# Squares of x moved from ScalarE to Pool, from the second column group on, in a hybrid decoder layer on eight cores

## Chip, cores and metric

The kernel runs on the 8 cores of one Trainium2 chip, each core on its own tokens and without messages between them. The time is that of the slowest core, in microseconds (us); three runs of the kernel before are shown below. The profile is of one execution on its slowest core, core 6, and its times count from the first instruction of that core.

## What is computed

One decoder layer: a normed input goes through one combined projection, whose parts feed a gated linear recurrence and a differential attention; then come an output projection, a gated feed-forward part and gated per-layer inputs. The change touches the first norm only. Cut to what leads there:

```python
def _rmsnorm(x, g, eps=1e-6):
    xf = x.astype(jnp.float32)
    y = xf * lax.rsqrt(jnp.mean(xf * xf, axis=-1, keepdims=True) + eps)
    return (y * g.astype(jnp.float32)).astype(x.dtype)

h = _rmsnorm(x, lw['norm_pre_mix'])
u = h @ lw['w_in']
xl, gl, q, k, v = jnp.split(u, SPLITS, axis=-1)
# xl: causal convolution, two gates, recurrence; k: rotary embedding; q, k, v: attention
```

## The kernel before

Each core holds 2050 columns (tokens), transposed: model dimension on partitions, 8 blocks of 128. In the first stage, `project`, they go by in five groups of 410 columns, numbered 0 to 4. For every group TensorE runs jobs of 24 matmuls (`projection`, L834), each job one block of 128 outputs: a float32 product made of three passes over a high and a low part (`products`, L163, matmuls on L167). Groups 0 to 3 have 12 jobs: 4 for xl, 4 for k, 4 for v. After jobs 2 to 5 comes a pair of gate products (`gate`, L818, matmuls on L825), which need the convolved xl of VectorE (`convolve`, L653) and free gate banks from ScalarE. After job 6 comes the norm sum of the next group (`norm_sum`, L814, matmul on L816), which needs the squares of its x summed down to 128x410.

The engines have fixed programs, written out in order, with semaphores between them. What touches the change:

- SP (`project_sync`, L414) issues all loads. x of groups 0 and 1 is loaded at the start, in four quarters of 820 columns per partition (two of the eight blocks, L424), in turn with the kept weights. x of a later group g + 2 goes out in group g + 1's time, after the rotated k of group g has been stored (wait at L456) and group g's jobs are done.
- ScalarE (`project_scalar`, L522): `square` (L526, instruction on L531) squares four quarters of x into `squares`, each after a wait for its quarter. It is called for group 0 at the start, and for group g + 1 behind the gates of j = 3 in group g (L602). Around it ScalarE takes results out of PSUM (`evacuate`), applies the gate functions (`gates`, L562), splits weights in group 0 (`split_hi`, L260), takes the root of the norm sum (`std`, L533) and makes the high part of the normed x (`hi_quarter`).
- Pool (`project_gpsimd`, L499): `sums(g)` waits for the four squares, adds the upper half of the blocks to the lower (128x1640), then again (128x820), both on L505, and the last two into `rstd` (128x410, L508). After the sums of group 1, Pool makes the low parts of kept weights 7 to 11 (`split_lo_pool`, L278, on L281), for which TensorE waits in group 0. Then come the sums of groups 2 to 4.
- VectorE (`project_vector`, L636): at the start the normed x of group 0, weight splits (L276) and a run of small steps on constants (L729 to L763), then by group the convolution (L656 to L660), `head` (L675 to L677), the normed x of the next group (L645, L651), the recurrence (`states`, L686 to L692) and the rotation of k (`rotate`, L703 to L705), after which SP may load the next x.

Squares and x of a group share memory with the high and low part of the normed x of the group two before.

Of the kernel before, what the change touches and what calls it, by code (L numbers as in the profile page):

```python
# [19 lines left out]
ALU = mybir.AluOpType  # L20
# [14 lines left out]
LAST = GROUPS - 1  # L35
# [54 lines left out]
QS = KD // 4  # L90
# [86 lines left out]
def build(nc, io):  # L177
    with ExitStack() as stack:
# [112 lines left out]
        for b in range(2):  # L291
            if b == 1:
# [30 lines left out]

        v_out = [sem(f"v_stored_{n}") for n in range(HEADS)]
        stages = [project(nc, io, sem, S, small, ones, ident, sp8, half_sp, neg_half_sp, half_b, eps, nlam, sub08, k_new, v_new, h_last, h_both,
                conv_both, hs, rope, room, hT, squares, x, k_f, kk, v_f, mask, q_raw, q_swap, q_cos, gl, qq, q8, idx, loaded, stored, keys_split, v_out, load_kept, load_chunk, split_hi, split_lo, split_lo_pool, lo_ready, blocks,
                w_lo, job_done, own_done, evacuated, own_taken, gl_used, k_of_last)]
# [33 lines left out]
def project(nc, io, sem, S, small, ones, ident, sp8, half_sp, neg_half_sp, half_b, eps, nlam, sub08, k_new, v_new, h_last, h_both,  # L361
# [22 lines left out]
    with ExitStack() as ctx:  # L384
# [5 lines left out]
        x_in = [[sem(f"x_in_{b}_{q}") for q in range(4)] for b in range(2)]  # L390
# [2 lines left out]
        const_ready, set_up = sem("derived_constants"), sem("constants_set")  # L393
        sq_ready, sum_ready, ss_done, std_ready = sem("squares_ready"), sem("square_sums_ready"), sem("norm_sums_done"), sem("std_ready")
        h_ready, h_hi, h_lo = sem("normed_f32"), sem("normed_hi"), sem("normed_split")
        halved = sem("squares_halved")
        xc_ready, gates_done, gates_used, decay_ready = sem("convolved_ready"), sem("gates_done"), sem("gates_taken"), sem("decay_ready")
        quot_ready, root_ready, lru_done = sem("quotients_ready"), sem("roots_ready"), sem("states_done")
        swapped, sin_ready, k_ready = sem("k_swapped"), sem("k_sine_ready"), sem("k_rotated")
# [99 lines left out]
        def project_gpsimd(pool):  # L499
            def sums(g):  # L500

                pool.wait_ge(sq_ready, 4 * g + 4)
                a = squares[g % 2]
                for n, half in enumerate((KD // 2, KD // 4)):
                    nc.gpsimd.tensor_tensor(a[:, 0:half], a[:, 0:half], a[:, half:2 * half], ALU.add).then_inc(halved, 1)  # L505
                    pool.wait_ge(halved, 2 * (g - 1) + n + 1)
                pool.wait_ge(h_ready, 4 * g)
                nc.gpsimd.tensor_tensor(sum_sq[:], a[:, 0], a[:, 1], ALU.add).then_inc(sum_ready, 1)  # L508

            sums(1)  # L510
            for n in range(POOL_LO, N_KEPT):
                split_lo_pool(pool, n)
            for g in range(2, GROUPS):
                sums(g)
            pool.wait_ge(job_done, N_KEPT * LAST)
            pool.memset(q_swap[:], 0.0).then_inc(q_set, 1)

            pool.wait_ge(own_taken, N_OWN)
            pool.wait_ge(lru_done, GROUPS)
            nc.gpsimd.tensor_tensor(hs[:, :, OWN_AT:], hs[:, :, OWN_AT:], gl[:], ALU.mult).then_inc(gl_used, 1)  # L520

        def project_scalar(act):  # L522
# [3 lines left out]
            def square(g):  # L526
                b = g % 2
                for q in range(4):
                    k = slice(QS * q, QS * q + QS)
                    act.wait_ge(x_in[b][q], 16 * (g // 2 + 1))  # L530
                    A.activation(squares[b][:, k], x[b][:, k], ACT.Square).then_inc(sq_ready, 1)  # L531

            def std(g):  # L533

                act.wait_ge(ss_done, g + 1)
                link(A.activation(rstd[:], norm_ps[:, 0:G], ACT.Ln, bias=eps[:, 0:1], scale=1.0 / D))
                A.activation(rstd[:], rstd[:], ACT.Exp, scale=-0.5).then_inc(std_ready, 1)  # L537

            def hi_quarter(g, q):
                act.wait_ge(h_ready, 4 * g + q + 1)  # L540
                k = slice(QS * q, QS * q + QS)
                A.activation(hT[g % 2][:, 0, k], x[g % 2][:, k], ACT.Copy).then_inc(h_hi, 1)

            def evacuate(g, j):
                n = N_KEPT * g + j
                act.wait_ge(job_done, n + 1)
                bank = acc[n % 4][:, 0:G]
                if j < LC:
                    wait_if_any(act, xc_ready, LC * (g - 1) + j + 1)
                    A.activation(xpad[:, j, TAPS - 1:], bank, ACT.Copy).then_inc(evacuated, 1)  # L550
                elif j < LC + HEADS:
                    if j == LC:
                        wait_if_any(act, k_out, 16 * g)
                    A.activation(k_raw[:, j - LC], bank, ACT.Copy).then_inc(evacuated, 1)
                else:
                    h = j - LC - HEADS
                    wait_if_any(act, v_out[h], 16 * g)
                    if g == LAST:
                        A.activation(v_new[:, h:h + 1], bank[:, SAMPLE:SAMPLE + 1], ACT.Copy)
                    A.activation(v_stage[:, h], bank, ACT.Copy).then_inc(evacuated, 1)  # L560

            def gates(g, c):  # L562
                act.wait_ge(gates_done, LC * g + c + 1)
                wait_if_any(act, lru_done, g)
                wait_if_any(act, decay_ready, LC * g + c)
                for h, (own, other) in enumerate(((slice(0, HD), slice(HD, P)), (slice(HD, P), slice(0, HD)))):
                    A.activation(hs[own, c], gate_ps[h][other, 0:G], ACT.Tanh, bias=half_b[own, LC + c:LC + c + 1], scale=0.5)
                    ins = A.activation(r_tanh[own], gate_ps[h][own, 0:G], ACT.Tanh, bias=half_b[own, c:c + 1], scale=0.5)  # L568
                link(ins)
                A.nop().then_inc(gates_used, 1)  # L570
                A.activation(quot[:, c], r_tanh[:], ACT.Tanh, bias=half_sp[:, c:c + 1], scale=half_sp[:, c:c + 1])
                A.activation(decay[:, c], r_tanh[:], ACT.Exp, bias=neg_half_sp[:, c:c + 1], scale=neg_half_sp[:, c:c + 1]).then_inc(decay_ready, 1)

            def roots(g):
                act.wait_ge(quot_ready, LC * (g + 1))
                A.activation(quot[:], quot[:], ACT.Sqrt, scale=0.25).then_inc(root_ready, 1)
# [16 lines left out]
            for g in range(GROUPS):  # L593
                for j in range(N_KEPT):
                    if g == 0 and j + 2 < N_KEPT:
                        split_hi(act, j + 2)
                    evacuate(g, j)
                    if 2 <= j < 2 + LC:
                        if g == 0 and j == 2:
                            act.wait_ge(const_ready, 1)  # L600
                        gates(g, j - 2)
                    if j == 3 and g < LAST:  # L602
                        square(g + 1)
                    if j == 6 and g < LAST:
                        std(g + 1)
                    if j in (7, 8) and g < LAST:
                        hi_quarter(g + 1, 2 * j - 14)
                        hi_quarter(g + 1, 2 * j - 13)
                    if j == 8 and g < LAST or j == 7 and g == LAST:
                        roots(g)  # L610
                    if g == LAST and 4 <= j < 4 + SLOTS:
                        split_hi(act, N_KEPT + j - 4)
                    if g == LAST and j == 7:
                        break
# [11 lines left out]
            for h in range(HEADS):  # L626
# [4 lines left out]
                if h < 2:  # L631
                    act.wait_ge(keys_in[h], 16)
                    k = slice(HALF_KEYS * h, HALF_KEYS * h + HALF_KEYS)
# [177 lines left out]
        def project_tensor(pe):  # L811
# [48 lines left out]
            for j in range(LC + HEADS, N_KEPT):  # L860
                pe.wait_ge(own_taken, N_OWN - 3 + j - LC - HEADS)
                projection(LAST, j)
    return project_sync, project_gpsimd, project_scalar, project_vector, project_tensor


# [913 lines left out]
```

## Time and profile before

| | |
|---|---|
| time, median of 3 runs | 775.53 us (775.5 to 776.83) |
| the profiled execution | 778.56 us |
| its span on core 6, the slowest | 776.5 us (cores: 762.3 to 776.5) |
| projection stage | about the first 355 us of the span |
| Pool in the span | 43 instructions, 77.9 us |

Times in the rows below are starts and durations in us on that core unless another core is named. "Idle before" in square brackets is the time for which the engine stood still before the row, and what ended it. Rows of one operation in a run are merged (x4). PE is TensorE, DVE VectorE, ACT ScalarE, SPq the queue of SP.

### The profile page before, as it was taken

Reading aid. Unit: us, or ns where it says so; the run is one execution under the profiler, and the core shown is the slowest. Engines: PE = TensorE matmul, PEld = TensorE weight load, DVE = VectorE, ACT = ScalarE, POOL = GpSimd, SP = SyncE. Lnnn points to the kernel's source line nnn. Section 1 sums busy time; section 2 is a strip of 40 time slices with the busy share of each in tenths; the row PEclk is TensorE's granted clock in tenths of the full one; section 3 lists DMA queues with packets and bytes.
Section 4 is the critical chain, followed back from the end, with each engine's and each line's share of the span. In section 5 each row is a group of like instructions: output and inputs, shape, how many; then the busy total and the mean of one; then the engine's idle time right before and its main releaser. Section 6 shows DMA issues by size and latency. Waiting matters only on the chain.

```text
span 776.5 us, 11307 instructions; the slowest of 8 cores (762.3 to 776.5 us)
## 1 busy us (share of the span) xinstructions
PE 696.6 (90%) x4540; PEld 642.7 (83%) x4540; DVE 479.8 (62%) x695; ACT 422.9 (54%) x638; POOL 77.9 (10%) x43
## 2 busy tenths in 40 slices
PE   3999999999999999894587999987999999999992
PEld 1878888988998999893366689976999999999891
DVE  3879974864954955842466583367566665544764
ACT  5598268358359347512386675534544444544462
POOL 0035103003003000014121200002000000000200
PEclk9999999999999999998589998999999999999996
DMA  8900391290290251499821131151555555555321
GB/s 236 303 8 1 44 188 56 62 144 2 43 164 1 45 77 55 142 134 238 231 82 41 70 136 52 35 173 42 190 179 186 191 172 186 186 190 177 124 82 55
DMA packets 32932, 91.67 MB, mean 118 GB/s; under 512 B 4656, under 2 KB 14128, under 8 KB 31856
## 3 DMA queue, kind: packets, MB, share of 16 engines
q1 hardware_dynamic: 32240, 88.85, 43.5%
q0 software_dynamic: 640, 2.10, 1.0%
q8 instruction: 36, 0.59, 0.3%
q14 instruction: 16, 0.13, 0.1%
HBM read 79.23 MB, written 10.53 MB: 116 GB/s over the span
## 4 chain that ended last, share of the span: by engine, by line
PE 61%; DVE 15%; DMA 10%; ACT 8%; issue 2%; SPq 2%; POOL 1%; POOLq 0%; ACTq 0%; DVEq 0%
PE acc L167 20%; PE scores_ps L167 19%; PE turned L167 10%; DMA x<-x 6%; PE out_ps L1233 4%; DMA keys<-scratch_kT 3%; PE scores_ps L1202 3%; PE turned L1212 2%; DVE states L689 2%; DVE x L645 1%; DVE weights L276 1%; PE gates L825 1%; DVE normed L651 1%; DMA weights_raw<-weights 1%; ACT recurrence_gate L568 1%
## 5 line engine op out<-in xcount | busy, mean ns | idle before, releaser
L167 PEld LDWEIGHTS acc<-normed,weights_kept 128*128 128x128 f32 x960 | 178.1, 189 | 15.5 <-issue 5.6
L167 PE MATMUL acc<-normed,weights_kept 128*128 128x410 f32 x960 | 187.0, 353 | 3.3 <-POOL weights_kept L281 3.1
L276 DVE TENSOR_TENSOR weights<-weights_raw,weights 128x1024 fp32r<-128x1024 f32 x92 | 112.5, 1225 | 105.4 <-ACT weights L270 104.4
L270 ACT ACTIVATE weights<-weights_raw 128x1024 fp32r<-128x1024 f32 x92 | 97.2, 1057 | 70.3 <-PE scores_ps L167 42.6
L167 PE MATMUL acc<-normed,weights 128*128 128x410 f32 (+1 forms) x672 | 119.6, 338 | 8.9 <-DVE normed L651 5.9
L167 PEld LDWEIGHTS acc<-normed,weights 128*128 128x128 f32 x672 | 115.4, 194 | 14.6 <-issue 7.1
L167 PE MATMUL scores_ps<-normed_own,weights 128*128 128x258 f32 x768 | 93.2, 282 | 0.0
L167 PEld LDWEIGHTS scores_ps<-normed_own,weights 128*128 128x128 f32 x768 | 92.5, 189 | 0.0
L167 PE MATMUL turned<-normed_own,weights 128*128 128x258 f32 x480 | 60.6, 283 | 5.1 <-POOL normed_own L1419 3.1
L167 PEld LDWEIGHTS turned<-normed_own,weights 128*128 128x128 f32 x480 | 58.4, 189 | 7.2 <-issue 3.3
L1084 DVE CUSTOM_DVE_ANT_0 scores<-scores_ps,mask 128x1024 f32<-128x1024 f32 x32 | 37.9, 1222 | 40.4 <-PE scores_ps L1202 28.4
L1202 PE MATMUL scores_ps<-keys_split,queries 64*128 64x512 f32 x192 | 32.6, 481 | 19.9 <-DVE chunk_maxima L1084 14.0
L167 PE MATMUL scores_ps<-feed_forward,weights 128*128 128x258 f32 x396 | 47.8, 282 | 0.0
L167 PEld LDWEIGHTS scores_ps<-feed_forward,weights 128*128 128x128 f32 x396 | 47.6, 189 | 0.0
L1202 PEld LDWEIGHTS scores_ps<-keys_split,queries 64*128 64x128 f32 x192 | 20.7, 224 | 28.0 <-issue 12.6
L505 POOL TENSOR_TENSOR squares<-squares 128x1640 f32<-128x1640 f32 (+1 forms) x8 | 23.5, 2932 | 190.1 <-ACT squares L531 189.8
L979 ACT ACTIVATE scores<-scores,minus_maximum 128x2048 f32<-128x2048 f32 x16 | 32.0, 2000 | 16.6 <-DVE minus_maximum L1092 16.6
L658 DVE SCALAR_TENSOR_TENSOR convolved<-xl_behind_its_past,small_constants,convolved 128x410 f32<-128x410 f32 x60 | 38.8, 646 | 2.1
L550 ACT ACTIVATE xl_behind_its_past<-acc 128x410 f32<-128x410 f32 x20 | 10.2, 512 | 51.4 <-PE acc L167 51.2
L1233 PEld LDWEIGHTS out_ps<-values,weights_T 128*128 128x128 f32 x256 | 33.7, 212 | 3.4 <-issue 2.9
L1233 PE MATMUL out_ps<-values,weights_T 128*128 128x128 f32 x256 | 36.1, 299 | 0.2 <-ACT weights_T L986 0.2
L645 DVE SCALAR_TENSOR_TENSOR x<-x,small_constants,rstd 128x410 f32<-128x410 f32 x40 | 25.0, 694 | 16.9 <-ACT rstd L537 16.8
(241 smaller groups left out, 882.3 us busy)
## 6 DMA issues: line engine op xcount, KB each, us to landing
weights_raw<-weights SPq DMA_DIRECT2D x92, 512.0 KB, 3.5
x<-x SPq DMA_DIRECT2D x20, 410.0 KB, 15.0
weights_kept_raw<-weights SPq DMA_DIRECT2D x12, 512.0 KB, 15.0
scratch_vT<-v_columns SPq DMA_DIRECT2D x20, 205.0 KB, 7.9
scratch_kT<-k_columns SPq DMA_DIRECT2D x5, 820.0 KB, 13.2
keys<-scratch_kT SPq DMA_DIRECT2D x3, 1024.0 KB, 7.3
values_T<-scratch_vT SPq DMA_DIRECT2D x3, 1024.0 KB, 5.1
rope_tables<-rope SPq DMA_DIRECT2D x5, 410.0 KB, 14.7
```

What stands on the lines that cost most here:

```text
L167: ins = nc.tensor.matmul(out, lhs(k, a), rhs(k, b), start=first and k == 0 and i == 0, stop=last and k == n - 1 and i == 2)
L270: nc.scalar.activation(kept_slot(n)[:, 0], raw[n % RAWS][:], ACT.Copy).then_inc(w_hi, 1)
L276: nc.vector.tensor_tensor(w[:, 1], whole, w[:, 0].bitcast(F32), ALU.subtract).then_inc(w_lo, 1)
L505: nc.gpsimd.tensor_tensor(a[:, 0:half], a[:, 0:half], a[:, half:2 * half], ALU.add).then_inc(halved, 1)
L645: ins = V.scalar_tensor_tensor(x[g % 2][:, k], x[g % 2][:, k], gain[:, k:k + 1], rstd[:], ALU.mult, ALU.mult)
L658: link(V.scalar_tensor_tensor(y, xpad[:, c, j:j + G], conv_w[:, c, j:j + 1], y, ALU.mult, ALU.add))
L689: ins = V.tensor_tensor_scan(hs[:, c, 0:n], decay[:, c, 0:n], hs[:, c, 0:n], h_last[:, c:c + 1], ALU.mult, ALU.add)
L979: A.activation(prob[u % 2][:, c], prob[u % 2][:, c], ACT.Exp, bias=nm[:, u % 2, c:c + 1], scale=QSCALE, accum_out=ls[:, u % 2, c:c + 1]).t ...
L1084: V.tensor_tensor_reduce(out=prob[u % 2][:, c, k], in0=s_ps[c][:], in1=mask[:, u % TILES, k], scale=1.0, scalar=-BIG, op0=ALU.add, op1=ALU ...
L1202: ins = T.matmul(s_ps[c][:, 512 * n:512 * n + 512], qq[rows, a, h, t * P:t * P + P], kk[rows, b, half * 1024 + 512 * n:half * 1024 + 512 * ...
L1212: ins = T.transpose(wt_ps[n % 2][:, j * P:j * P + P], src[:, (4 * key[2] + j) * P:(4 * key[2] + j + 1) * P], ident[:])
L1233: ins = T.matmul(o_ps, wT[:, part, j * P:j * P + P], vv[:, t], start=t == 0, stop=t == KEYS - 1)
```

## The change

Pool's `sums(g)` gets four multiplications ahead of its additions, one for each quarter of x, each behind a wait for that quarter; they count up a new semaphore, `squared`, on which Pool itself waits before it adds. The call of `square(g + 1)` in ScalarE's loop is dropped, so that ScalarE squares only group 0. VectorE, TensorE and SP have the same programs.

```diff
-        halved = sem("squares_halved")
+        halved, squared = sem("squares_halved"), sem("squares_by_pool")
@@ def sums(g)
-                pool.wait_ge(sq_ready, 4 * g + 4)
                 a = squares[g % 2]
+                for q in range(4):
+                    k = slice(QS * q, QS * q + QS)
+                    pool.wait_ge(x_in[g % 2][q], 16 * (g // 2 + 1))
+                    nc.gpsimd.tensor_tensor(a[:, k], x[g % 2][:, k], x[g % 2][:, k], ALU.mult).then_inc(squared, 1)
+                pool.wait_ge(squared, 4 * g)
                 for n, half in enumerate((KD // 2, KD // 4)):
                     nc.gpsimd.tensor_tensor(a[:, 0:half], a[:, 0:half], a[:, half:2 * half], ALU.add).then_inc(halved, 1)
@@ in the loop of project_scalar
-                    if j == 3 and g < LAST:
-                        square(g + 1)
```

## Rows read from the trace of the kernel before

**Rows 1.** The page: busy time, share of the span, instructions of each engine.

```profile
PE 696.6 (90%) x4540; PEld 642.7 (83%) x4540; DVE 479.8 (62%) x695; ACT 422.9 (54%) x638; POOL 77.9 (10%) x43
```

**Rows 2.** Timeline of PE: start, duration, line, operation, count, idle before.

```profile
36.75 0.96 PE L825 MATMUL gates<-convolved,gate_weights 64*128 64x410 f32 x4 [1.29 <-DVEq L670]
...
88.74 13.67 PE L167 MATMUL acc<-normed,weights 128*128 128x410 f32 x72
...
120.77 0.96 PE L825 MATMUL gates<-convolved,gate_weights 64*128 64x410 f32 x4 [1.56 <-ACTq L570]
...
126.28 0.85 PE L816 MATMUL norm_sums<-rstd,ones 128*128 128x410 f32 x2
...
185.99 0.85 PE L816 MATMUL norm_sums<-rstd,ones 128*128 128x410 f32 x2
...
245.13 0.85 PE L816 MATMUL norm_sums<-rstd,ones 128*128 128x410 f32 x2
```

**Rows 3.** SP's issues of x (timeline), and landing times of line 424.

```profile
14.01 5.75 SPq L424 DMA_DIRECT2D x<-x  x4
...
98.87 2.68 SPq L424 DMA_DIRECT2D x<-x  x4
...
155.19 2.81 SPq L424 DMA_DIRECT2D x<-x  x4
...
DMA to landing us min/median/max: 3.3/15.0/18.9
```

**Rows 4.** Timeline of Pool: sums and first weight split of group 0; last sum.

```profile
51.60 6.59 POOL L505 TENSOR_TENSOR squares<-squares 128x1640 f32<-128x1640 f32 x2 [51.16 <-ACT squares L531]
58.28 1.14 POOL L508 TENSOR_TENSOR rstd<-squares 128x410 f32<-128x410 f32 x1
59.37 2.73 POOL L281 TENSOR_TENSOR weights_kept<-weights_kept_raw,weights_kept 128x1024 fp32r<-128x1024 f32 x1
...
123.43 1.14 POOL L508 TENSOR_TENSOR rstd<-squares 128x410 f32<-128x410 f32 x1
```

**Rows 5.** Line 505: durations in ns (min/median/max), first and last start, forms.

```profile
L505 POOL TENSOR_TENSOR squares<-squares x8: 1940/3246/3736, 51.6 to 240.3; 128x1640 f32<-128x1640 f32 x4, 128x820 f32<-128x820 f32 x4
```

**Rows 6.** Timeline of DVE at the start; small steps: first and last of 18.

```profile
29.40 1.22 DVE L276 TENSOR_TENSOR weights<-weights_kept_raw,weights 128x1024 fp32r<-128x1024 f32 x1 [2.40 <-ACT weights L263]
30.54 0.17 DVE L741 RECIPROCAL softplus<-softplus_steps 128x4 f32<-128x4 f32 x1
...
33.67 0.23 DVE L763 TENSOR_SCALAR page_rows<-page_rows,small_constants 128x4 int32<-128x4 int32 x1
...
34.34 2.01 DVE L658 SCALAR_TENSOR_TENSOR convolved<-xl_behind_its_past,small_constants,convolved 128x410 f32<-128x410 f32 x3
```

**Rows 7.** Timeline of DVE beside Pool: first and last of four, then one alone.

```profile
52.50 3.88 DVE L276 TENSOR_TENSOR weights_kept<-weights_kept_raw,weights_kept 128x1024 fp32r<-128x1024 f32 x1 [3.87 <-ACT weights_kept L263]
...
59.89 2.65 DVE L677 SCALAR_TENSOR_TENSOR quotient<-decay_squared,quotient 128x410 f32<-128x410 f32 x1
62.69 0.58 DVE L675 SCALAR_TENSOR_TENSOR states<-states,convolved 128x410 f32<-128x410 f32 x1
```

**Rows 8.** Timeline of ACT: squares in groups 0 and 1.

```profile
48.32 3.20 ACT L531 ACTIVATE squares<-x 128x820 f32<-128x820 f32 x4
...
113.61 3.97 ACT L531 ACTIVATE squares<-x 128x820 f32<-128x820 f32 x4 [0.76 <-DMA x<-x]
```

**Rows 9.** Core 0: PE timeline; a window: busy times, PEclk (1.00: 2.4 GHz), DMA.

```profile
20.17 16.29 PE L167 MATMUL acc<-normed,weights 128*128 128x410 f32 x72 [6.60 <-DVE normed L651]
...
20.17:26.00 5.83, 5.83 (x18) 5.52 (x19) 5.80 (x8) 2.73 (x3) 0.00 (x0) 0.52 0.96 306
```

**Rows 10.** Later stages, timelines: a multiplication on Pool; a split on Pool beside DVE.

```profile
337.25 2.42 POOL L520 TENSOR_TENSOR states<-states,recurrence_gelu 128x1032 f32<-128x1032 f32 x1 [67.67 <-ACT recurrence_gelu L623]
...
414.00 2.40 POOL L955 TENSOR_TENSOR keys_split<-keys,keys_split 128x1024 fp32r<-128x1024 f32 x1 [7.50 <-ACT keys_split L975]
...
415.37 1.23 DVE L1084 CUSTOM_DVE_ANT_0 scores<-scores_ps,mask 128x1024 f32<-128x1024 f32 x1 [2.20 <-PE scores_ps L1202]
```

## The prediction

> **What bounds the kernel now.** I read the table of busy times first: TensorE is busy 90% of the span, the other engines far less [rows 1]. So a change on ScalarE and Pool counts only where TensorE waits. I then read TensorE's own timeline over the projection (the first 355 us) at the places where it stands still or could [rows 2]. Between two norm sums of an undisturbed group it needs 245.13 - 185.99 = 59.14 us, and the stretch before took 59.71. So from the second group on it is nearly saturated; what is left are short waits for ScalarE, as the 1.56 us at 120.77. Those come from the squares: ScalarE, in order, waits with them for x, and the next group's gates stand behind them. In group 1 its four squares spread over 3.97 us instead of 3.20, because x was still landing [rows 8]. Group 0 is looser: from its first gate at 36.75 to the start of group 1 at 88.74 TensorE takes 51.99 us for nine jobs, four gates and a norm sum. A job and its gate (120.77 to 126.28 is such a pair) take 5.5 us, a job alone 4.6, so that is four times 5.5 and five times 4.6: 45 us of work and 7 us of waits. In front of that gate, too, TensorE waits 1.29 us, for VectorE's convolution.
>
> The last view is Pool against VectorE. Pool's additions come at 51.6 to 59.4 in group 0, and in the same microseconds VectorE's steps grow: the split at 52.50 takes 3.88 us instead of 1.23 [rows 6, 7], a step of 0.58 us becomes 2.65 at 59.89 [rows 7]. Four steps of VectorE, 3.0 us of work (1.23 + 3 x 0.58), end at 62.54 only, half a microsecond after Pool's fourth instruction (59.37 + 2.73 = 62.10) [rows 4, 7]. So while Pool's instructions follow one another, VectorE gets about one step through after each.
>
> **The change part by part.** *Removed:* four ScalarE squares in each of groups 0 to 3, 3.2 us each time and up to 3.97 with the wait [rows 8], and with them Pool's wait for ScalarE. *Added:* sixteen Pool multiplications of 128x820, four per group, each waiting for one quarter of x. None is in the trace. A Pool addition of 128x820 takes 1.94 us at the least, one of 128x1640 3.74 [rows 5]; a multiplication of 128x1032 took 2.42 [rows 10], which by length is 1.92 for 820 columns. I take 1.94. One group's Pool work is then 4 x 1.94 + 3.74 + 1.94 + 1.14 (the last addition [rows 4]) = 14.6 us where it was 6.8. No DMA and no queue entry moves on SP. Behind Pool's new waits for x stand, in group 0, its five splits of kept weights, for which TensorE waits; the sums ahead of them now end before ScalarE supplies the first of these weights (Pool began it at 59.37 [rows 4]), so none gets later. In the later groups nothing but the next sums stands behind.
>
> *Start-up, the largest term.* The second group's x is issued at 14.01 and x lands 15.0 us after issue (median) [rows 3], so at 29.0. Before, Pool did nothing until ScalarE came to its squares at 48.3. Now it starts at 29.0 and runs seven instructions end to end, 14.6 us. Just then VectorE is the one that TensorE waits for: the split at 29.40, eighteen small steps from 30.54 to 33.8, then the first convolution, whose three long steps end at 36.35, and the gate 0.4 later [rows 6, 2]. Seven of the eighteen small steps and all three long ones read two tensors of SBUF, as do all the steps that were held in rows 7. With one held step let through after each of Pool's instructions: the split after the first (1.03 us), six small ones (0.15 each) after the others, and Pool ends at 29.0 + 14.6 + 1.9 = 45.4 or so. VectorE then has the remaining small steps (0.8) and the convolution (2.6) to do: 48.8, gate at 49.1 instead of 36.75, +12.3 us. If the small steps slip past Pool and only splits and convolution steps are held, the gate comes at 44 and the split behind it at 47, +8.9 us; if all eighteen steps are held, +13.5. I take +12.3: the held steps in rows 7 are of the same kind, two tensors in, and there one passed per instruction.
>
> A custom step of VectorE at 415.37, which reads one tensor from PSUM and one from SBUF, kept its 1.23 us inside Pool's 414.00 to 416.40 [rows 10]. [...]
>
> *The rest of group 0.* ScalarE is paced there by gates and weight splits and loses 3.2 us of work; Pool's additions no longer hold VectorE between 52 and 62. At least the 3.2 us come back, at most the 7 us that TensorE waits; I take -4.9, by following ScalarE's order: its splits for Pool come 3.2 us earlier, and half of what VectorE lost to the additions is seen by TensorE. Group 1 starts +7.4.
>
> *The later groups: Pool's longer chain.* The x of group 2 is issued at 98.87, and I move this by the same +7.4: 106.3, landing 121.3. Then 14.6 us of Pool and 1.2 for VectorE's steps that get in between (a split in between cost the pair of additions at 51.60 6.59 - 5.68 = 0.9 us [rows 4, 5]; some six shorter steps fall here, 0 to 3.6): the sums are ready at 137.1. TensorE would be there at 126.28 - 1.56 + 7.4 = 132.1. It waits 5.0 us and loses its old 1.56: +3.5 (2.3 to 7). From then on a loop counts: norm sum, normed x, states, k rotated, SP's next x. From norm sum to issue it takes 155.19 - 126.28 = 28.9 us [rows 2, 3]; with 15.0 for landing, 15.8 for Pool and 0.1 it is 59.8 against TensorE's 59.14 and the 59.71 of before. Landings reach 18.9, so I put +0.8 for each of the two further groups (0.1 to 2.5): +1.6.
>
> *The clock.* After 6.6 us of waiting, core 0 was granted 0.52 from 20.17 to 26 [rows 9], nearly its lower level of 1.2 GHz, so 2.8 us of work were lost there. The new wait before the gate is about 12 us long and TensorE has no slack behind it: +2.0 (0 to 2.8).
>
> Sum: 12.3 - 4.9 + 3.5 + 1.6 + 2.0 = **+14.5 us**. The profiled execution took 778.56 us (span 776.5 and 2.1 around it), 3.0 above the median 775.53. Differences don't depend on that, so I forecast 775.53 + 14.5 = **790.0 us**. Its own range is 784.6 (start-up at +8.9, no clock loss) to 795 (start-up at +13.5, rest of group 0 at -3.2, chain and loop 1 us more each).
>
> **The rivals.**
> 1. *Pool doesn't hold VectorE* (faster). If VectorE keeps the upper hand in the start-up and in the head steps, the gate stays at 36.75 and the interleaving of 1.2 us goes. Group 1 starts -4.9, x of group 2 lands at 109.0, sums at 123.6, TensorE there at 119.8: a wait of 3.8, less the old 1.56, is +2.3. The loop of 58.6 is shorter than 59.14, so the 0.6 us of the third group come back. -4.9 + 2.3 - 0.6 = -3.2, 772.4 us. It decides if the start-up costs less than 3 us. Against it stand rows 7; for it, that VectorE's short steps leave Pool little time to get in. 7%.
> 2. *Only the start-up slips through, later groups as forecast* (no change): -4.9 + 3.5 + 1.6 = +0.2, 775.7 us. It needs a Pool that is late at 29 us and yet held none of the convolution; x lands in time in rows 3, so 4%.
> 3. *The longer Pool chain is hidden in the later groups*, because x is issued earlier than I moved it (states and rotation of group 0 were held by Pool's splits, and those move too). Then the old waits of 1.56 and 0.6 are gained: 12.3 - 4.9 + 2.0 - 2.2 = +7.2, 782.7 us. 12%.
> 4. *The clock falls after each of the four new waits*, 2.8 us each time, and the loop doesn't take it up: 12.3 - 4.9 + 3.5 + 1.6 + 11.2 = +23.7, 799.2 us. Against it: where TensorE waits for the loop anyhow, slower matmuls shorten the wait only. 8%.
>
> **How the numbers follow.** Forecast 69%, rivals 7, 4, 12 and 8%. Some 0.2% (1.6 us) is what a measurement can tell from no change. Faster 0.07 (rival 1), same 0.04 (rival 2), slower 0.89. The range leaves out rivals 1, 2 and 4 (19%) and nothing of the forecast or rival 3: from 780, below rival 3, where the low start-up bound of +8.9 with -7 for the rest of group 0 also comes near, to 798.
>
> **What would show each step.** On Pool, four steps of about 2 us from 29 us on. VectorE's small steps between 31 and 45 us with single durations of 2 us and the first gate at 49 (right), or at 37 (rival 1). ScalarE without squares after the first group and without waits for x. The norm sums of groups 2 to 4 waiting for Pool's last addition (5, 1 and 1 us), or not at all (rival 3). Distances between norm sums of about 60 us. A lower granted clock behind 49 us, and behind each norm sum if rival 4 holds. The prediction falls if the first gate moves by less than 5 us, or if TensorE comes to the second norm sum after Pool.

## The result, and the profile after

The changed kernel takes 781.46 us (median of 6 runs) where the kernel before took 775.74 in the same comparison: 1.0071 times, 95% interval 1.0039 to 1.0103, or +5.5 us (3.0 to 8.0). A second comparison gave 1.0076 (1.0053 to 1.0098). One run of each kernel, of 812.28 and 841.91 us, fell in a slower state of the chip; it counts in the medians and not in the ratio. The forecast was 790.0, or +14.5: slower is right, the size is more than twice too large. The profiled execution of the changed kernel took 781.82 us, with a span of 780.0 on core 0, the slowest of eight (763.5 to 780.0).

The page of the changed kernel, first part: busy time, share of the span, instructions of each engine.

```profile
PE 697.4 (89%) x4540; PEld 644.1 (83%) x4540; DVE 504.3 (65%) x695; ACT 409.8 (53%) x622; POOL 103.9 (13%) x59
```

Against [rows 1], sixteen instructions went from ScalarE to Pool. VectorE has the same 695 instructions, since its program didn't change, and is busy 24.5 us longer; the rows below show which steps grew at the start.

Timeline of Pool and of SP, core 0: start, duration, line, operation, count, idle before.

```profile
27.82 7.07 POOL L506 TENSOR_TENSOR squares<-x 128x820 f32<-128x820 f32 x4 [27.37 <-DMA x<-x]
34.97 5.65 POOL L509 TENSOR_TENSOR squares<-squares 128x1640 f32<-128x1640 f32 x2
40.70 0.92 POOL L512 TENSOR_TENSOR rstd<-squares 128x410 f32<-128x410 f32 x1
...
119.45 7.12 POOL L506 TENSOR_TENSOR squares<-x 128x820 f32<-128x820 f32 x4 [28.05 <-DMA x<-x]
126.65 6.18 POOL L509 TENSOR_TENSOR squares<-squares 128x1640 f32<-128x1640 f32 x2
132.91 1.13 POOL L512 TENSOR_TENSOR rstd<-squares 128x410 f32<-128x410 f32 x1
```

```profile
106.19 2.79 SPq L424 DMA_DIRECT2D x<-x  x4
```

The first block starts 1.2 us ahead of the forecast (27.8 for 29.0) and ends at 41.6; the second lies from 119.4 to 134.0. Four squares take 7.1 us, where the forecast had 7.8. Before, Pool's work here was only the additions of [rows 4, 5]. SP issues the x of group 2 at 106.19, 7.3 us later than in [rows 3] (98.87), where the forecast had 7.4, and Pool starts on it after 13.2 us, not 15.0.

Timeline of DVE, core 0, in Pool's first block.

```profile
28.79 1.67 DVE L276 TENSOR_TENSOR weights<-weights_kept_raw,weights 128x1024 fp32r<-128x1024 f32 x1 [2.40 <-ACT weights L263]
30.38 0.17 DVE L743 RECIPROCAL softplus<-softplus_steps 128x4 f32<-128x4 f32 x1
30.58 1.31 DVE L744 TENSOR_TENSOR softplus<-softplus,softplus_steps 128x4 f32<-128x4 f32 x1
31.92 1.49 DVE L745 TENSOR_SCALAR softplus_steps<-softplus_steps 128x4 f32<-128x4 f32 x1
33.44 1.47 DVE L746 TENSOR_TENSOR softplus<-softplus,softplus_steps 128x4 f32<-128x4 f32 x1
34.95 0.16 DVE L747 TENSOR_TENSOR softplus<-softplus,softplus_steps 128x4 f32<-128x4 f32 x1
35.14 3.50 DVE L748 TENSOR_SCALAR softplus_steps<-softplus_steps 128x4 f32<-128x4 f32 x1
...
38.88 1.77 DVE L750 TENSOR_SCALAR softplus<-softplus 128x4 f32<-128x4 f32 x1
...
40.76 0.89 DVE L752 TENSOR_SCALAR half_softplus<-softplus 128x4 f32<-128x4 f32 x1
...
43.59 2.01 DVE L660 SCALAR_TENSOR_TENSOR convolved<-xl_behind_its_past,small_constants,convolved 128x410 f32<-128x410 f32 x3
```

Steps on four numbers per partition, 0.2 us each in [rows 6], take up to 3.50 us, as long as the Pool instruction beside them (the first 128x1640 addition, 3.65 us from 34.97). On this core seven long steps stand beside seven Pool instructions, on each of the others six. Four of the seven are TENSOR_SCALAR with one tensor in, which the forecast had let pass. The convolution, 34.3 to 36.4 in [rows 6], comes after Pool's block: it isn't stretched itself, only late, and ends at 45.6.

Timeline of PE, core 0.

```profile
46.00 1.74 PE L827 MATMUL gates<-convolved,gate_weights 64*128 64x410 f32 x4 [10.54 <-DVEq L672]
47.67 6.77 PE L167 MATMUL acc<-normed,weights 128*128 128x410 f32 x24
...
55.26 4.77 PE L167 MATMUL acc<-normed,weights_kept 128*128 128x410 f32 x24
...
96.06 13.67 PE L167 MATMUL acc<-normed,weights 128*128 128x410 f32 x72
...
134.09 1.73 PE L818 MATMUL norm_sums<-rstd,ones 128*128 128x410 f32 x2 [1.96 <-POOL rstd L512]
135.01 24.16 PE L167 MATMUL acc<-normed,weights_kept 128*128 128x410 f32 x120
...
195.13 0.85 PE L818 MATMUL norm_sums<-rstd,ones 128*128 128x410 f32 x2
...
254.25 0.85 PE L818 MATMUL norm_sums<-rstd,ones 128*128 128x410 f32 x2
```

The wait before the first gate grew from 1.29 us [rows 2] to 10.54. Behind it the gate took 1.74 instead of 0.96 and the next job 6.77 instead of 4.77: 2.8 us lost. A window of core 0 shows why; its columns are the length, the busy time and instructions of PE, PEld, DVE, ACT and Pool, then PEclk (1.00 is 2.4 GHz), the share of DMA and GB/s.

```profile
46.00:54.40 8.40, 8.40 (x30) 6.83 (x30) 7.82 (x13) 5.98 (x8) 0.00 (x0) 0.64 0.01 2
54.40:62.00 7.60, 7.60 (x39) 6.13 (x39) 5.08 (x9) 6.75 (x11) 0.00 (x0) 1.00 0.00 0
```

The granted clock is 0.64 behind the wait, between its lower level of 1.2 GHz and its full 2.4, and 1.00 after that. [Rows 9] had a low clock behind a wait too, 0.52. The norm sum of group 2 waits 1.96 us for Pool; those of groups 3 and 4 don't wait. ScalarE makes no squares behind those of group 0, so the squares of [rows 8] and their wait for x are gone from it.

One core's times scatter, so the table takes the starts of the same PE rows as means over the eight cores of a profile; for the kernels before and after, over two profiled executions each. "x vs before" is the measured ratio with its interval, from runs of one comparison. The starts come from several comparisons, and the two executions of the kernel before differ by 1.6 us at norm sum 4 (244.7 and 243.1), so a single entry is not better than that.

| kernel | first gate | norm sum 1 | group 1 | norm sum 2 | norm sum 3 | norm sum 4 | x vs before |
|---|---|---|---|---|---|---|---|
| before | 36.5 | 61.2 | 88.7 | 125.5 | 184.7 | 243.9 | 1 |
| after | 45.5 | 70.1 | 95.1 | 133.0 | 193.0 | 252.3 | 1.0071, 1.0076 |
| e1 | 36.5 | 61.1 | 88.6 | 126.7 | 186.7 | 246.1 | 1.0032 (1.0011 to 1.0053) |
| e2 | 45.9 | 70.4 | 95.4 | 131.3 | 190.5 | 249.6 | 1.0085 (1.0060 to 1.0111) |
| e3 | 45.5 | 71.1 | 99.0 | 135.1 | 194.3 | 253.4 | 1.0070 (1.0035 to 1.0106) |
| e4 | 41.9 | 67.7 | 95.5 | 131.8 | 191.1 | 250.4 | one execution, no interval |
| e6 | 36.3 | 58.9 | 85.7 | 121.9 | 181.1 | 240.5 | 0.9949 (0.9926 to 0.9971) |
| e7 | 36.5 | 59.1 | 85.8 | 122.0 | 181.2 | 240.3 | 0.9955 (0.9924 to 0.9985) |
| e8 | 36.4 | 59.0 | 85.8 | 128.6 | 190.0 | 250.0 | 1.0053 (1.0028 to 1.0077) |
| e9 | 36.2 | 63.4 | 91.2 | 128.2 | 188.0 | 247.4 | 1.0068 (1.0040 to 1.0096) |
| e10 | 36.3 | 63.6 | 91.1 | 133.1 | 195.0 | 256.4 | 1.0109 (1.0065 to 1.0153) |

Of the changed kernel's loss 9.0 us arise before the first gate, 2.6 come back until group 1 starts, and 2.0 are lost again by norm sum 4: +8.4. The time shows +5.5.

### The profile page after: what moved, and what is told of

The parts are those of the page before. It is cut to its first block, busy times and chain, and to the rows that moved or that the text cites. A ratio compares the mean times of both kernels' runs of the same rounds, so it can differ in the third digit from the quotient of the medians.

```text
span 780.0 us, 11307 instructions; the slowest of 8 cores (763.5 to 780.0 us)
## 1 busy us (share of the span) xinstructions
PE 697.4 (89%) x4540; PEld 644.1 (83%) x4540; DVE 504.3 (65%) x695; ACT 409.8 (53%) x622; POOL 103.9 (13%) x59
## 4 chain that ended last, share of the span: by engine, by line
PE 66%; DVE 14%; DMA 7%; ACT 6%; POOL 3%; issue 2%; SPq 1%; POOLq 0%; ACTq 0%; DVEq 0%
PE acc L167 25%; PE scores_ps L167 19%; PE turned L167 10%; PE out_ps L1235 4%; DMA keys<-scratch_kT 3%; PE scores_ps L1204 3%; DMA x<-x 3%; PE turned L1214 2%; DMA weights_raw<-weights 2%; PE gates L827 2%; DVE weights L276 1%; DVE x L647 1%; DVE convolved L660 1%; DVE normed L653 1%; POOL squares L506 1%
## 5 line engine op out<-in xcount | busy, mean ns | idle before, releaser
L167 PEld LDWEIGHTS acc<-normed,weights_kept 128*128 128x128 f32 x960 | 179.2, 189 | 13.2 <-ACT k_columns L558 4.7
L167 PEld LDWEIGHTS acc<-normed,weights 128*128 128x128 f32 x672 | 118.2, 198 | 14.6 <-issue 7.1
L167 PE MATMUL acc<-normed,weights 128*128 128x410 f32 (+1 forms) x672 | 122.2, 343 | 8.6 <-DVE normed L653 5.9
L660 DVE SCALAR_TENSOR_TENSOR convolved<-xl_behind_its_past,small_constants,convolved 128x410 f32<-128x410 f32 x60 | 50.1, 836 | 2.1
L506 POOL TENSOR_TENSOR squares<-x 128x820 f32<-128x820 f32 x16 | 27.3, 1737 | 143.3 <-DMA x<-x 143.3
L1235 PEld LDWEIGHTS out_ps<-values,weights_T 128*128 128x128 f32 x256 | 31.4, 199 | 3.3 <-issue 2.8
L1235 PE MATMUL out_ps<-values,weights_T 128*128 128x128 f32 x256 | 33.9, 287 | 0.2 <-ACT weights_T L988 0.2
## 6 DMA issues: line engine op xcount, KB each, us to landing
x<-x SPq DMA_DIRECT2D x20, 410.0 KB, 11.9
rope_tables<-rope SPq DMA_DIRECT2D x5, 410.0 KB, 11.9
```

The lines of the kernel that those rows point to most:

```text
L167: ins = nc.tensor.matmul(out, lhs(k, a), rhs(k, b), start=first and k == 0 and i == 0, stop=last and k == n - 1 and i == 2)
L506: nc.gpsimd.tensor_tensor(a[:, k], x[g % 2][:, k], x[g % 2][:, k], ALU.mult).then_inc(squared, 1)
L660: link(V.scalar_tensor_tensor(y, xpad[:, c, j:j + G], conv_w[:, c, j:j + 1], y, ALU.mult, ALU.add))
L1235: ins = T.matmul(o_ps, wT[:, part, j * P:j * P + P], vv[:, t], start=t == 0, stop=t == KEYS - 1)
```

## The experiments

**The change in halves.** In e1 ScalarE keeps the squares of group 1, and Pool makes those of groups 2 to 4; e2 is the reverse.

```diff
 # e1, in sums(g); e2 has the two cases exchanged
+                if g == 1:
+                    pool.wait_ge(sq_ready, 8)
+                else:
+                    for q in range(4):
...
 # e1, in project_scalar; e2: 0 < g < LAST
-                    if j == 3 and g < LAST:
+                    if j == 3 and g == 0:
+                        square(1)
...
```

> The changed kernel, but the squares of group 1 stay on ScalarE, behind the gates of j = 3 in group 0; Pool squares groups 2 to 4. Theory A (Pool's work at 28 to 42 us holds VectorE's start-up, and this is the loss): the first gate is back near 37 us, against 46 in the changed kernel; the norm sum of group 2 comes within 2 us of that before (126.3), and the time lies between 2 us below and 2 us above before. Theory B (the loss is the longer chain of squares and sums behind x in the later groups): the first gate is back too, but TensorE waits some 2 us or more for Pool at each of the three later norm sums and the time stays 4 us or more above before.

> The other half of the change alone: Pool squares group 1, ScalarE squares groups 0 and 2 to 4 as before. Theory A: the first gate at about 46 us, the start of group 1 some 7 us later than before, and the time 4 to 8 us above before, as the whole change has. Theory B: the later groups are as before, so the time is within 2 us of before.

Measured: e1 +2.5 us (0.9 to 4.1), e2 +6.6 us (4.7 to 8.6). The time of e1 lies between what its two theories gave; its starts are those of theory A. The table puts the halves apart: in e1 the first gate is back at 36.5, and the starts are late only from norm sum 2 on. Its row on PE, on core 7 of e1, the longest wait of the eight:

```profile
127.49 0.95 PE L823 MATMUL norm_sums<-rstd,ones 128*128 128x410 f32 x2 [3.04 <-POOL rstd L515]
```

On core 2 it is 0.65, the shortest. In e2 the gate is at 45.9, and no norm sum waits. So the loss is mainly the first block's, the later three add some 2 us. At norm sum 4 the halves nearly add up to the whole (+2.2 and +5.7 against +8.4). The times don't add up (2.5 + 6.6 = 9.1 against 5.5 and 5.9); their intervals of some 2 us each way leave room for that.

The two kernels themselves were run beside them:

> The changed kernel unaltered, on the same chip as the two halves. Both theories: the first gate at 46 us, the norm sum of group 4 some 7 us later than before, the time 3 to 8 us above before. If the attention stage gives back 3 us by its own (as it seems in the first profile: 122.7 us from the first scores to the output projection against 125.9, means of 8 cores), it does so here again; if that was chance of one execution, the stage takes as long as in the kernel before.

> The kernel before, a second profile of it, to see how far the stages differ from one execution to the next. Expected: first gate 36 to 37 us, norm sum of group 4 at 242 to 246 us on the cores; the attention stage, if it is a matter of chance, anywhere from 117 to 131 us on single cores and not near the same mean of 125.9.

Measured: 1.0076 (1.0053 to 1.0098), and 775.47 us in one execution. The attention stage took 120.1 us in the first and again 125.9 in the second (means of eight cores), so by the expectations the 3 us were not chance of one execution.

**Only the extra work on Pool.** e3 is the kernel before, with ScalarE's squares kept. Pool makes the same seven instructions on the x of group 1 as well, at the same place, and its result is thrown away, since ScalarE writes the squares again behind it.

```diff
+            a = squares[1]
+            for q in range(4):
+                k = slice(QS * q, QS * q + QS)
+                pool.wait_ge(x_in[1][q], 16)
+                nc.gpsimd.tensor_tensor(a[:, k], x[1][:, k], x[1][:, k], ALU.mult).then_inc(extra, 1)
...
+                        if g == 0:
+                            act.wait_ge(extra, 7)
```

> The kernel before, with Pool's start-up work of the change added and nothing taken away: four multiplications of the quarters of group 1's x as they land, and three additions; ScalarE then squares the same x again and all goes on as before. Theory A (these seven instructions hold VectorE's start-up): the first gate near 46 us, VectorE's steps of 0.2 us grow to 1.5 us and more while Pool's instructions run, start of group 1 and all norm sums some 9 to 11 us later than before (nothing is gained on ScalarE here), and the end 6 to 10 us later. Theory B (the late gate comes from ScalarE's missing squares or another part of the change): first gate 36 to 37 us and the time within 2 us of before. How much of the shift at the norm sum of group 4 is left at the end also shows whether the attention stage takes a part back.

Measured: gate at 45.5 as in the changed kernel, +5.5 us (2.7 to 8.3), a little less than theory A's 6 to 10. Timeline of PE, core 5 of e3:

```profile
45.76 1.74 PE L836 MATMUL gates<-convolved,gate_weights 64*128 64x410 f32 x4 [9.29 <-DVEq L681]
```

Nothing was taken from ScalarE, so the late gate comes from Pool's work alone. From gate to group 1 e3 needs 53.4 us, the changed kernel 49.6: 3.8 us are what ScalarE's squares and Pool's late additions cost in group 0.

**Pool that only writes.** e4 puts nine memsets of 128x1640 on Pool at that place, 13.8 us in all, instead of the seven instructions.

```diff
+            pool.wait_ge(x_in[1][0], 16)
+            for n in range(9):
+                pool.memset(squares[1][:, 0:4], 0.0).then_inc(extra, 1)
+                pool.wait_ge(extra, n + 1)
...
+                        if g == 0:
+                            act.wait_ge(extra, 9)
```

> The kernel before, with nine Pool memsets of 128x1640 from the landing of group 1's x on, in the same stretch and of about the same length (some 14 us); they write memory and read none. If Pool's reading is what excludes VectorE's steps, nothing is held: first gate 36 to 37 us, small steps of 0.2 us. If any work of Pool holds VectorE, the first gate comes at 42 us or later.

Measured: 783.69 us in one execution, gate at 41.9, so 5.4 late instead of 9.0. Neither expected outcome came whole: the gate is late, but not every step is held. Timelines of POOL and DVE, core 1 of e4:

```profile
28.48 13.78 POOL L512 MEMSET squares<- 128x1640 f32 x9 [28.03 <-DMA x<-x]
```

```profile
29.16 1.23 DVE L276 TENSOR_TENSOR weights<-weights_kept_raw,weights 128x1024 fp32r<-128x1024 f32 x1 [2.40 <-ACT weights L263]
...
31.54 0.16 DVE L750 TENSOR_TENSOR softplus<-softplus,softplus_steps 128x4 f32<-128x4 f32 x1
31.73 0.17 DVE L751 TENSOR_TENSOR softplus<-softplus,softplus_steps 128x4 f32<-128x4 f32 x1
31.93 1.09 DVE L752 TENSOR_SCALAR softplus_steps<-softplus_steps 128x4 f32<-128x4 f32 x1
...
34.59 1.49 DVE L755 TENSOR_SCALAR half_gate_bias<-small_constants 128x8 f32<-128x8 f32 x1
...
36.63 0.98 DVE L763 COPY conv_out<-small_constants 128x8 f32<-128x8 f32 x1
36.71 0.90 DVE L764 TENSOR_TENSOR sample_taps<-small_constants 128x12 f32<-128x12 f32 x1
```

This sorts the steps. With Pool only writing, the split and the two-tensor steps keep their 1.23 and 0.16 us, but for the one at 36.71, which ends with the held COPY ahead of it (37.61 both); TENSOR_SCALAR and COPY are held up to 1.49. With Pool reading, all of these kinds are held (the COPY in e8, below). The Trainium skill, page "SBUF — State Buffer", section "Who interferes with whom", states both: two SBUF inputs contend with a Pool instruction that reads, not with one that only writes, and tensor_scalar and copy can enter two-port modes that contend with Pool. The traces agree with both, by the steps just named.

**The price of a square.** e5 runs eight Pool instructions of 128x820 at the start of the program, on lines of their own: multiplication and addition, each with one operand read twice and with two operands.

```diff
+            for _ in range(2):
+                link(nc.gpsimd.tensor_tensor(lo, hi, hi, ALU.mult))
+                link(nc.gpsimd.tensor_tensor(lo, lo, hi, ALU.mult))
+                link(nc.gpsimd.tensor_tensor(lo, hi, hi, ALU.add))
+                link(nc.gpsimd.tensor_tensor(lo, lo, hi, ALU.add))
...
```

> The kernel before, with eight Pool instructions of 128x820 at its very start, where VectorE has little to do: twice each a multiplication with the same operand twice, one with two different operands, an addition of the same operand, and one of two different operands. In the changed kernel the squares took 1.64 us and in the kernel before the addition 1.94. If the same operand is what makes the square cheaper, both kinds with one operand take 1.64 and both with two take 1.94; if it is the multiplication, both multiplications take 1.64.

Measured: 781.74 us in one execution. Timeline of POOL, core 7 of e5, the two that begin before VectorE's first long step at 5.34:

```profile
2.29 1.55 POOL L514 TENSOR_TENSOR squares<-squares 128x820 f32<-128x820 f32 x1
3.91 1.91 POOL L515 TENSOR_TENSOR squares<-squares 128x820 f32<-128x820 f32 x1
```

A multiplication of a tensor by itself takes 1.55 us, one of two tensors 1.91, the same on all eight cores; the second ends half a microsecond into VectorE's step, so not all of the difference need be its operands. The later ones lie beside VectorE and scatter from 1.77 to 2.78, so multiplication and addition can't be told apart from them, and the question of the expectation stays open.

**ScalarE in its own idle time.** In e6 all squares stay on ScalarE, but it makes those of group 1 before the first gate, where it has nothing to do. Pool's additions wait until group 0 is convolved.

```diff
 # sums(g)
+                if g == 1:
+                    pool.wait_ge(xc_ready, LC)
 # project_scalar; square() now takes the quarters to be squared
+                    if g == 0 and j in (1, 2):
+                        square(1, (0, 1, 2) if j == 1 else (3,))
-                    if j == 3 and g < LAST:
+                    if j == 3 and 0 < g < LAST:
```

> The kernel before, with group 1's squares on ScalarE, but in its idle time before the first gate (three quarters behind the second evacuation, the fourth behind the third), and Pool's additions of them held back until VectorE has convolved four chunks of group 0; the later groups as before. Theory A (ScalarE's 3.2 us in front of the fourth gate cost, and Pool's work costs only while VectorE's start-up runs): first gate near 37 us, no wait of TensorE for ScalarE at the fourth gate (1.7 us before), start of group 1 and all that follows 3 to 5 us earlier, time 2 to 5 us below before. Rival (group 0 is paced by VectorE's splits and heads and Pool's splits alone): start of group 1 within 1 us of before, time within 1 us.

Measured: -4.0 us (-5.8 to -2.3), the gate where it was, group 1 3.0 us earlier, as theory A said. What the change takes off ScalarE in group 0 is real; to have it, no other engine is needed.

**Pool's first block behind the start-up, and x earlier.** e9 is the changed kernel, with the first block of Pool behind group 0's convolution. In e10 SP also issues the x of later groups ahead of its wait for the rotated k. e7 is e6 with that earlier x. e8 is e7 with the squares of groups 2 to 4 on Pool.

```diff
 # e9 and e10, in sums(g)
+                if g == 1:
+                    pool.wait_ge(xc_ready, LC)
 # e10, e7 and e8, in project_sync; the store of k and the load of rope follow behind
+                if g + 2 < GROUPS:
+                    sp.wait_ge(job_done, N_KEPT * (g + 1))
+                    for q in range(4):
+                        load_x(g + 2, q)
+                sp.wait_ge(k_ready, g + 1)
```

> The changed kernel, but Pool's first block (squares and additions of group 1) waits until VectorE has convolved all four blocks of group 0. Theory A (the cost is the hold of VectorE's start-up by Pool's reads, before the first gate): the gate is back at 36.5 us instead of 45.5 (means over the cores), Pool runs from about 48 to 62.5, so the first norm sum comes about 1.5 us later than in the kernel before (near 62.8 instead of 61.2), its weight splits 3 us later, and group 1 starts within 1.5 us of the kernel before (87.5 to 90.5); group 2's norm sum waits about 2 us for Pool as in the changed kernel. In all 1.002 to 1.004 of the kernel before (+1.5 to +3 us), where the changed kernel gave 1.0071 and 1.0076. Rival B (the cost is Pool's longer chain itself, wherever it lies): the time stays at 1.006 or more, with the loss now in front of the first norm sum or in group 0's last jobs.

Measured: +5.3 us (3.1 to 7.5), no better than the changed kernel. The gate is back at 36.2, so the hold of the start-up is gone as theory A said. But the price came back at the next place. Timelines of POOL and PE, core 5 of e9:

```profile
48.59 7.75 POOL L508 TENSOR_TENSOR squares<-x 128x820 f32<-128x820 f32 x4 [48.14 <-DVEq L674]
...
62.65 1.13 POOL L514 TENSOR_TENSOR rstd<-squares 128x410 f32<-128x410 f32 x1
```

```profile
63.83 1.74 PE L820 MATMUL norm_sums<-rstd,ones 128*128 128x410 f32 x2 [4.47 <-POOL rstd L514]
66.48 25.21 PE L167 MATMUL acc<-normed,weights_kept 128*128 128x410 f32 x120 [0.91 <-POOL weights_kept L281]
```

The block lasts 15.2 us beside VectorE, TensorE is there 4.5 us before its end, and the 120 matmuls behind the wait take 25.21 us, where e7 has 23.05 for as many at norm sum 2 on the same core: the granted clock was 0.51 from 63.8 to 72.0, near its lower level. Rival B has its part of the truth: neither of the two places tried for this block in group 0 was free.

> The kernel of e9_pool_after_convolution, and SP issues the x of a later group as soon as the jobs of the group two before are done, ahead of its wait for the rotated k: about 10 us earlier. Theory A (group 2's norm sum waits for Pool only because x is issued late): that wait of some 2 us is gone, norm sums 59.2 us apart, time 1.5 to 2 us less than e9, so 0.999 to 1.002 of the kernel before. Rival (the waits of the later groups come from Pool being held by VectorE, or k's store, now behind four more issues, becomes late): the wait stays, or another takes its place at the evacuation of k, and the time is that of e9.

> The kernel of e6_early_squares (all squares on ScalarE, those of group 1 before the first gate), and x of the later groups issued about 10 us earlier. In e6 the norm sums were 59.2 and 59.4 us apart, so theory A expects little: ScalarE's squares no longer wait for x, at most 1 us gained, 0.992 to 0.995 of the kernel before. It stands here as the partner of e8_early_x_pool. Rival (x is loaded at a worse time for the other transfers): slower than e6, 0.997 or more.

> As e7_early_x, but the squares of groups 2 to 4 are made by Pool, as in the changed kernel. Only the engine differs from e7. Theory A (with x early enough Pool's 14 us end before TensorE asks, and ScalarE's 3.2 us per group weren't on the path): the same time as e7 within 0.2%, no norm sum waits for Pool, VectorE's steps beside Pool grow without being missed. Rival B (Pool's reads cost in every group, by holding VectorE's convolution and the normed x): 0.3% or more slower than e7, with gates or the normed x late. Rival C (ScalarE's 3.2 us are worth something in each group): 0.3% or more faster.

Measured: e10 +8.5 us (5.1 to 11.9), e7 -3.5 (-5.9 to -1.2), e8 +4.1 (2.2 to 6.0). Early x by itself gains nothing: e7 is no faster than e6. Theory A fell in e10 and e8: with x early no norm sum of groups 2 to 4 waits any more (that of group 1 still waits 4.5 us in e10), and yet e8 is 7.6 us slower than e7, from which it differs only in the engine of twelve squares. Of the 9.7 us by which e8 is behind e7 at norm sum 4, 6.7 arise in group 1. Timelines of POOL, DVE and PE, core 5 of e8:

```profile
93.96 6.90 POOL L509 TENSOR_TENSOR squares<-x 128x820 f32<-128x820 f32 x4 [12.89 <-DMA x<-x]
```

```profile
93.91 1.83 DVE L663 TENSOR_SCALAR convolved<-xl_behind_its_past,small_constants 128x410 f32<-128x410 f32 x1 [0.15 <-DVE k_columns L712]
95.78 5.52 DVE L665 SCALAR_TENSOR_TENSOR convolved<-xl_behind_its_past,small_constants,convolved 128x410 f32<-128x410 f32 x3
101.34 3.48 DVE L667 COPY xl_behind_its_past<-xl_behind_its_past 128x3 f32<-128x3 f32 x1
```

```profile
104.94 1.74 PE L832 MATMUL gates<-convolved,gate_weights 64*128 64x410 f32 x4 [5.52 <-DVEq L677]
```

Core 5 of e7, the same steps of DVE and the same gate, without Pool beside them:

```profile
93.95 0.50 DVE L659 TENSOR_SCALAR convolved<-xl_behind_its_past,small_constants 128x410 f32<-128x410 f32 x1
94.49 2.01 DVE L661 SCALAR_TENSOR_TENSOR convolved<-xl_behind_its_past,small_constants,convolved 128x410 f32<-128x410 f32 x3
96.53 0.17 DVE L663 COPY xl_behind_its_past<-xl_behind_its_past 128x3 f32<-128x3 f32 x1
```

```profile
99.74 0.96 PE L828 MATMUL gates<-convolved,gate_weights 64*128 64x410 f32 x4
```

Five steps, 2.7 us of work in e7 (93.95 to 96.70), take from 93.9 to 104.8 in e8. x that lands at 94 instead of 119 starts Pool's block just where VectorE convolves for group 1's first gate: the start-up's hold once more, one group later. This gate waits on all eight cores of e8, 1.75 to 6.51 us, and on seven of eight in e10, up to 6.94. The other 3 us of e8 arise in groups 2 and 3 and weren't traced to a step. In the changed kernel the late x keeps Pool's later blocks away from that place.

## Why the prediction was right in sign and wrong in size

**Start-up hold, +12.3: the mechanism was right, the size wrong; +9.0 measured.** e3 shows that Pool's work alone makes the gate late, and e9 that the gate comes back without it. Three numbers of the step were off (core 0): Pool began at 27.8, not 29.0; its block with what VectorE put in between lasted 13.8 us, not 16.5; behind it VectorE needed 4.4 us to the gate, not 3.7. That is 1.2 + 2.7 - 0.7 = 3.2 us, and taken from the forecast's 49.1 it gives 45.9, where the trace has 46.0. The 2.7 are the larger part. I priced a square by instructions with two operands, 1.94 us [rows 5]; it reads one, and takes 1.55 alone (e5) and three times out of four here: four times 0.39 makes 1.6 of the 2.7. Of the 1.9 us that VectorE's steps in between were to cost Pool, only 1.0 are seen: the second square took 2.54 us, beside VectorE's split at 28.79. So on this core Pool was held up by the split, as forecast, and not by the small steps.

**Which steps are held: wrong.** The forecast let all one-tensor steps pass and took +12.3 over +13.5, because all held steps in [rows 7] had two tensors in. The custom step of [rows 10] that it set beside them ends at 416.60, 0.2 us after Pool's instruction and not inside it, and with one of its inputs in PSUM it is not the same kind of step as a TENSOR_SCALAR. The trace has TENSOR_SCALAR held for 3.50 us, and e4 shows that it is held even by a Pool that only writes. In the sum it probably changed little: the number of long steps, six or seven by core, is that of Pool's seven instructions or one less, whatever their kind.

**Rest of group 0, -4.9, and clock, +2.0: near.** Together -2.9; the table has 6.4 - 9.0 = -2.6, with a clock loss of 2.8 on core 0. With that loss the rest of group 0 would be -5.4; e3, which keeps ScalarE's squares and the late additions, gives 3.8 for these two, so how the -2.6 divides is not settled.

**Group 2's wait, +3.5, and the loop, +1.6: mis-sized.** The table has +1.1 (7.5 - 6.4) and +0.9 (8.4 - 7.5). TensorE came to norm sum 2 at 132.1 on core 0, as forecast; the sums were ready at 134.0, not 137.1. Of these 3.1 us, 1.9 are the block's earlier start (119.4 for 121.3) and 1.2 its length (14.6 for 15.8). The start came from a landing of 13.2 us instead of 15.0. In the kernel before, the same x on this core was there 14.8 us after its issue (99.33 to 114.17), so 15.0 was a fair price, and why it landed faster isn't known.

**The stages behind the projection: no term in the forecast.** The cores reach the attention 8.1 us later than before (363.1 for 355.0, means of two executions each), but their spans are only 2.5 us longer on average; the slowest core, which counts, is +5.5 in time. From its first scores to its output projection a core took 125.9 us before and 121.4 after, but single cores lie between 114 and 131 in these executions. Over the 14 profiled executions, six that came to the attention before 358 us took 124.7 on average, eight later ones 122.6; but e1 took 121.4 at 356.8 and e8 124.6 at 360.8, so the arrival alone doesn't set it. That some of a delay is given back behind the projection is plainer in the runs behind the ratios: the mean span of the eight cores moved by +2.4 us in the changed kernel, +5.6 in e3 and +5.5 in e10, where norm sum 4 moved by 8.4, 9.5 and 12.5. The cause was not tried. It is open, and with it about 3 us of the miss.

So the miss of 9 us is made of 3.3 (start-up), 3.1 (later groups) and about 3 (given back behind the projection), less the 0.3 by which the rest of group 0 and the clock gave less back than forecast. Rival 3 (782.7, the later chain hidden) came nearest in time, but by luck: x was not issued earlier than the forecast moved it (106.19 for 106.3), and norm sum 2 does wait, 1.96 us here and 0.65 to 3.04 in e1. Rivals 1 and 2 fell with the first gate, 9.0 us late, and rival 4 with norm sums 3 and 4, which don't wait. The range (780 to 798) holds the time near its lower end.

## What to carry to other kernels

That Pool is idle doesn't make moving work to it free: price what VectorE does in the same microseconds, and whether TensorE waits for that. Loading earlier can make it worse, since the load's arrival sets where Pool's work falls (norm sum 4 at 256.4 in e10, at 247.4 in e9). First look whether the busy engine has an idle stretch a little earlier in its own program: four squares moved there on ScalarE gave -4.0 us (e6), the best measured beside e7, where the move to Pool gave +5.5.

## What was not expected of the hardware

A Pool multiplication of 128x820 by itself took 1.55 us, of two different tensors 1.91, the latter in part beside VectorE. A VectorE TENSOR_SCALAR on four numbers per partition took 3.50 us beside a reading Pool, a COPY of three numbers 3.48 (e8); beside a Pool that only writes, steps with two tensors kept their time unless they stood behind a held step, and one-tensor TENSOR_SCALAR and COPY didn't.
